# A decoder layer on eight cores: one-column activations behind the last tile of each function, and an earlier wait for the first two output tiles

## The diff under test

ScalarE gets a helper that runs a named function on one column (128 x 1) into a spare column of `small`, and then waits for that instruction's own semaphore. It is called ahead of the u tiles and behind them in each of the four rounds, behind the last z_a tile, and behind the last attention tile: ten calls. In TensorE's queue the waits ahead of the output tiles are moved into the loop, and ask for 62 of the 64 merge operations for tiles 0 and 1.

```diff
+        a_tl = sem("a_tl")
...
             w.wait_ge(g_cast, o_in[7])
-            w.wait_ge(a_m, 64)
-            w.wait_ge(v_m, 64)
             for t in range(16):
+                w.wait_ge(a_m, 62 if t < 2 else 64)
+                w.wait_ge(v_m, 62 if t < 2 else 64)
                 w.wait_ge(g_add, 28 + t // 4 + 1)
                 w.wait_ge(v_g, t - 3)
...
+            tables = iter(range(1, 99))
+
+            def table(func):
+
+                w.wait_ge(g_const, 3)
+                e.activation(out=small[:, 44:45], in_=onesf[:, 0:1], func=func).then_inc(a_tl, 1)
+                w.wait_ge(a_tl, next(tables))
+
...
                 for tc in range(NT):
                     if 4 * p + tc >= 3:
                         zb_out(4 * p + tc)
+                table(AF.Gelu_apprx_tanh)
                 for tc in range(NT):
                     n = 4 * p + tc
                     w.wait_ge(p_u, n + 1)
...
                     e.activation(out=ub[n % 4], in_=ps[:, 3 + n % 3, :], func=AF.Gelu_apprx_tanh, bias=bm[:, 8 + p:9 + p],
                                  scale=1.0).then_inc(a_u, 1)
+                table(AF.Silu)
...
             w.wait_ge(v_yb, 16)
+            table(AF.Ln)
             for s_ in plan:
...
+            table(AF.Tanh)
             for it in range(32):
```

## The program it belongs to

```python
h = x @ w_in + b_in                       # split: c_q, c_kv, k_pe, z_a, u, v, z_b, g_a, g_b
y_a = mla_attention(c_q, c_kv, k_pe, ...) * silu(z_a)     # 8 heads, causal softmax
y_b = gelu(u) * (tril(w_s) @ layer_norm(gelu(v)) + b_s) * silu(z_b)
merged = sigmoid(g_a) * (y_a @ w_oa) + sigmoid(g_b) * (y_b @ w_ob)
out = layer_norm(alpha * x + merged @ w_out)
```

## Where the time went without the edit

| | before |
|---|---|
| time, median of 3 runs | 726.25 us (725.93 to 726.26) |
| profiled execution: span of the slowest core (6) | 720.0 us |
| spans of all cores | 717.0 to 720.0 us |
| PE busy | 641.7 us (89%) |
| ACT busy | 395.1 us (55%) |
| DVE busy | 412.9 us (57%) |
| POOL busy | 257.8 us (36%) |
| chain that ended last | PE 72%, issue 8%, ACT 7%, DVE 6%, DMA 4% |

### Its profile

One profiled execution on the slowest core, in us unless ns is written; L12 is line 12 of the kernel. 1 busy time (PEld: TensorE's weight loads), 2 busy tenths in 40 slices (PEclk: granted clock), 3 DMA queues, 4 the chain that ended last, 5 costly groups with the idle time before them and its releaser, 6 DMA issues.

```text
span 720.0 us, 11362 instructions; the slowest of 8 cores (717.0 to 720.0 us)
## 1 busy us (share of the span) xinstructions
PE 641.7 (89%) x3150; PEld 286.9 (40%) x3210; DVE 412.9 (57%) x658; ACT 395.1 (55%) x674; POOL 257.8 (36%) x260
## 2 busy tenths in 40 slices
PE   3798979969979978999999999879999999999993
PEld 1343324424434534444444344324444444444441
DVE  5765768733354478888888888602222222223776
ACT  0565774674533378878778788873222222323664
POOL 4654233534540124211111111103444444443986
PEclk9999999979998999999999999999999999999997
DMA  8973034302221000010000000000644444511634
GB/s 262 302 229 103 15 104 104 118 1 63 84 63 56 29 3 1 1 61 1 2 1 1 2 1 1 1 1 1 204 176 147 127 137 122 171 59 30 234 147 176
DMA packets 26637, 60.15 MB, mean 84 GB/s; under 512 B 3152, under 2 KB 14928, under 8 KB 26448
## 3 DMA queue, kind: packets, MB, share of 16 engines
q1 hardware_dynamic: 26144, 58.96, 25.4%
q10 hardware_dynamic: 432, 0.45, 0.3%
HBM read 48.85 MB, written 8.39 MB: 79 GB/s over the span
## 4 chain that ended last, share of the span: by engine, by line
PE 72%; issue 8%; ACT 7%; DVE 6%; DMA 4%; POOL 1%; DVEq 0%; SPq 0%; ACTq 0%; POOLq 0%
PE ps L650 27%; PE ps L884 9%; PE ps L935 8%; PE ps L849 6%; PE ps L897 6%; PE ps L923 4%; PE ps L919 4%; DMA wst<-xTc 3%; ACT tmp L1063 3%; PE ps L665 2%; PE ps L792 2%; ACT ZA L1029 1%; DVE ZA L1228 1%; DVE mx L1278 1%; DMA wst<-w_v 1%
## 5 line engine op out<-in xcount | busy, mean ns | idle before, releaser
L650 PE MATMUL ps<-xTb,wbf 128*128 128x512 bf16 x874 | 206.8, 386 | 13.2 <-DVE ZA L1258 4.2
L1063 ACT ACTIVATE tmp<-ps 128x512 bf16<-128x512 f32 (+1 forms) x320 | 159.2, 531 | 40.5 <-PE ps L884 19.7
L650 PEld LDWEIGHTS ps<-xTb,wbf 128*128 128x128 bf16 x896 | 86.9, 99 | 116.7 <-issue 18.3
L884 PE MATMUL ps<-qT,kT 97*128 97x512 bf16 (+1 forms) x320 | 110.0, 349 | 21.4 <-ACT tmp L1063 16.8
L1278 DVE TENSOR_REDUCE mx<-ps 128x2 f32<-128x1024 f32 x96 | 113.7, 1215 | 4.9 <-PE ps L849 3.4
L897 PE MATMUL ps<-tmp,Vp 128*128 128x512 bf16 (+3 forms) x299 | 96.8, 347 | 0.2
L1302 DVE SCALAR_TENSOR_TENSOR Vp<-Vp,ps 128x512 f32<-128x512 f32 x32 | 22.0, 688 | 126.6 <-PE ps L923 126.6
L849 PE MATMUL ps<-kT,qT 96*128 96x512 bf16 (+2 forms) x320 | 89.1, 347 | 2.8 <-DVE mx L1278 2.0
L600 POOL TENSOR_TENSOR tmp<-tmp,ZA 128x512 f32<-128x512 f32 x16 | 20.2, 1265 | 192.1 <-ACT tmp L1072 192.1
L1282 DVE TENSOR_REDUCE mx<-ps 128x1 f32<-128x128 f32 (+3 forms) x128 | 56.7, 484 | 35.3 <-PE ps L852 34.8
L612 POOL TENSOR_TENSOR kT<-Vp 128x512 bf16<-128x512 f32 x32 | 40.5, 1265 | 82.3 <-DVE Vp L1304 82.3
(11 more groups left out here) (144 smaller groups left out, 867.2 us busy)
## 6 DMA issues: line engine op xcount, KB each, us to landing
wst<-w_g SPq DMA_DIRECT2D x36, 512.0 KB, 4.4
out<-xTb SPq DMA_DIRECT2D x15, 512.0 KB, 2.6
wst<-w_o SPq DMA_DIRECT2D x8, 512.0 KB, 6.3
qT<-x SPq DMA_DIRECT2D x8, 512.0 KB, 5.6
wst<-xTc SPq DMA_DIRECT2D x7, 512.0 KB, 8.4
qT<-xTc SPq DMA_DIRECT2D x6, 512.0 KB, 10.7
wst<-w_v SPq DMA_DIRECT2D x4, 512.0 KB, 5.9
qT<-nmT SPq DMA_DIRECT2D x128, 0.2 KB
```

The lines of the kernel that those rows point to most:

```text
L650: i = e.matmul(dst, lhsT=lhsT[:, dk, :], rhs=xTb[:, dk, ts(tc)], start=dk == 0, stop=dk == 7)
L884: i = e.matmul(ps[:, slot % 2, c0:512], lhsT=kT[0:97, h, j * 128:(j + 1) * 128], rhs=qT[0:97, h, c * 512 + c0:(c + 1) * 512], start=True, ...
L1063: e.activation(out=PT[slot % NP][:, c0:512], in_=ps[:, slot % 2, c0:512], func=AF.Exp, scale=QSCALE).then_inc(a_exp, 1)
```

## Forecast, written ahead of the run

PE was taken to bound the places changed (busy 89%, 72% of the chain). Output tiles 1.7, first Exp 1.0 and round 3 0.3, less 0.3 in round 0, gave 2.7 us: 726.25 to 723.5 us, range 722.0 to 725.0.

## Measured

Run time went down by 0.76%.

| | before | after |
|---|---|---|
| time, median of 5 runs each | 725.93 us (723.68 to 726.26) | 720.61 us (719.01 to 721.84) |
| ratio after / before | | 0.9924, 95% interval 0.9900 to 0.9947 |
| span of the slowest core in the profiled execution | 720.0 us | 720.0 us |
| spans of all cores | 717.0 to 720.0 us | 714.4 to 720.0 us |
| PE busy | 641.7 us | 650.3 us |

The time fell by 5.3 us between the medians, while both profiled executions have a slowest core of 720.0 us. The slowest of eight cores is a poor measure of so small a change, so the cores are read one by one. The higher PE busy time is not the change's: the trace before has 3150 of PE's 3210 matmuls, the trace after all of them. Executions in which the cores of one die or of both show a clearly lower granted clock and a time some per cent longer are left out throughout.

A forecast was written before the change was run, and what follows sets the result against it.

The forecast's parts named there:

- the earlier start of the output tiles: Output stage: tiles 0 and 1 need not await DVE's last merge operation; PE's whole 1.72 us idle time goes, 1.7 us saved.
- The Exp and Ln table: Attention start: the 1.28 us load between scores and first Exp moves behind the last z_a tile, saving about 1.0 us.
- Round 3: Table load ahead of the last four Gelu tiles, feeding POOL and the DVE work PE awaits 4.21 us; 0.3 us saved.
- POOL and DVE mostly pace that drain: End of round 3: reason for counting only 0.3 us saved of PE's 4.21 us wait for DVE.
- Round 0: ACT is behind and PE waits 2.93 us; the column and its own wait are added, an estimated 0.3 us lost.
- from 726.25 to 723.5 us: Whole kernel: the summed saving of 2.7 us taken off a starting time of 726.25 us.
- The strongest way to the slower side: Attention: columns force more loads between Ln and Exp, two of 1.28 us per head pair, about 760 us; slower 0.03.

## Afterwards

### Why the prediction had the direction and fell short in size

Faster was predicted, by 2.7 us to 723.5 us in a range of 722.0 to 725.0; measured were 720.61 us beside 725.93, a ratio of 0.9924 (0.9900 to 0.9947). The direction held, the time lies below the range. The places are taken in turn, then the step that failed. "The mean core" is the mean span of the eight cores, over all executions: 719.76 us before and 716.57 us after, 3.19 us less. Stretches are measured between fixed PE instructions, on 24 cores with and 24 without the part of the change in question.

The main cause of the gain is the earlier start of the output tiles, 1.87 of the 3.19 us by which the mean core became faster. The prediction took PE's whole idle time of 1.72 us ahead of them off. With only the wait for the output tiles changed every core was 1.87 us faster over the merge and its hand-over (164.18 to 162.31 us), and the kernel took 0.9957 of the time before. The idle time is not quite the whole price of the stop: 0.15 us more went with it.

The Exp and Ln table. The prediction said 1.0 us at the start of the attention, since PE lost 1.03 us there. Measured over 24 cores each, the attention went from 235.04 to 233.98 us, 1.06 less; with the one Ln column alone 233.95 us. The mechanism is right: with the load out of the way the third score matmul comes 1.19 us sooner behind the first. That the mean gain matches to 0.1 us is in part luck. Among cores whose granted clock stood equally long at its lower level (1.2 GHz) the attention is 1.5 to 1.7 us shorter with all ten columns (234.19 to 232.49 us where it never did), and 0.6 us of it is lost again because the cores stood there 5.3 us in place of 3.1 us. Neither was in the prediction, and the cause of neither is shown. The stage still has over 12 us of PE waits for Exp, spread over some 35 places of up to 1.2 us.

Round 3, the last of the four gating rounds, whose Gelu load holds up POOL and DVE. The prediction counted 0.3 us for moving it; it was 0.6 (53.78 to 53.18 us). The step that was short was "POOL and DVE mostly pace that drain". They do, but ScalarE's earlier Gelu also lets POOL and then DVE go earlier: DVE's first product was held until 0.55 us behind POOL's end in every trace and took 1.70 us without the columns of the gating rounds, 1.11 us with them. That it is round 3's Gelu column that does this is read from the traces; no run had it alone, but the mixing stretch up to round 3's own mixing has the same mean (47.3 us) with and without the columns, and with the column ahead of the attention as the only one the product still took 1.70 us and the stretch's lowest value stayed at 53.23 us, where with all columns it was 52.64.

Round 0, the first, where ScalarE is behind and the column stands in PE's way. The prediction counted 0.3 us lost for the column and the wait for its own semaphore, and it was 0.45: 0.20 us for the column and 0.26 us for the wait. Without that column PE's wait went from 3.39 us back to 2.93 us.

By these the sum is 1.87 + 1.06 + 0.60 - 0.45 = 3.1 us where the prediction had 2.7, and the mean core of all executions fell by 3.19 us. So the sum over the places was nearly right; what failed is the last step, "from 726.25 to 723.5 us". It took the three executions of the kernel before as its level, and it took the metric for one core's time, with the spread among the cores put at no change. Over 49 executions the kernel before averages 724.24 us, from 721.86 to 727.01; only 7 of them reach 725.9, and all three of the first did. The profile before showed this: its slowest core had 720.0 us, and the time lies about 1.55 us (1.50 to 1.68) above the slowest span in every execution whose spans are on hand, so the profiled execution would have been near 721.6 us, 4.4 to 4.7 us below the three beside it. From 724.24 us the same 2.7 us lead to 721.5, already below the range. The changed kernel's mean is 720.27 us; of the 1.3 us between, 0.5 are the mean core's 3.19 in place of 2.7, and 0.8 are the spread. Why the first three executions lay so high, by chance or by something in that session, is not shown.

The spread among the cores: the slowest lay 2.93 us above the mean core before and 2.15 us after, 0.78 us less with an interval of 0.2 to 1.4. No term of the prediction spoke of it. Its cause is not shown. What is shown is how a core falls behind: it starts late (its first v matmul lies between 107 and 112 us in both kernels), or it works the first 36 us of the attention at a granted clock of 0.91 in place of 1.00 and needs 236.1 us for the attention in place of 234.2. Fewer stops of PE did not make such stretches rarer: the granted clock over all cores and executions is 0.977 in both kernels, and in the attention the lower level was held longer with the columns, as said above.

The strongest way to the slower side, more table loads between Ln and Exp, did not occur: one load serves the attention in the changed kernel too, and a core makes 14 loads in both. (Its price was also added up too low: two loads of 1.28 us for each of 16 pairs are 41 us, and end near 765 us, not 760.) The Trainium skill, page "ScalarE: Activation LUTs", section "Table sets: the hidden batching unit", names one set that holds both functions, and the trace agrees. The section "What ACT_TABLE_LOAD costs" of the same page of the Trainium skill gives 1283 ns for the load and about 1380 ns for a drain with it. The loads here take 1283 ns. The drain is not in the traces, and there the measurement decides: in round 0 of the kernel before (core 1) the load begins 0.02 us behind the gate's last tile and the Gelu tile 0.01 us behind the load, and taking the load out of PE's way brought the third score matmul forward by 1.19 us, not by 2.7.

### What to carry to other kernels

A table load is worth moving only where PE waits behind it: of ten columns the one ahead of the attention gave about 1.1 us, the ones of the last gating round 0.6 us, that of the first round cost 0.45 us, and the others showed nothing clear of the scatter in their own stages. Place such a column where the engine is idle anyway, and not behind a back-to-back tile. Where alternating buffers are handed from one stage to the next, the last stage's full wait may be needed only by the later buffers; taking it apart gave the whole stop back here, 1.87 us, on every core alike. And when the metric is the slowest of many cores, compare stretches between fixed instructions on all cores before the times: they showed 1.87 us to the hundredth, where five runs of one kernel's time scatter by 2.6 to 2.8 us. Where a stretch depends on the clock, compare cores with equal time at the lower level: a mean of 1.06 us hid a gain of 1.5 to 1.7 us and a loss of 0.6 us.

### What the runs showed of the hardware

The length of a stretch without outside disturbance repeats to 0.01 us over eight cores and two chips (the merge, 164.18 us). The attention does not: without the columns it took 234.2, 235.0 or 236.1 us, to 0.15 us, on all 24 cores read, with 0, 3.4 or 6.8 us at the lower clock level, so a microsecond there cost 0.2 to 0.3 us. With the columns the steps are 232.5, 233.5, 234.4 and 235.5 us for 0, 3.4, 6.8 and 10.2 us. A DVE product with two SBUF inputs that met POOL products took 1.70 or 1.11 us in place of 0.68 us, and ended 0.55 us behind POOL's on all 64 cores read. One column on ScalarE with a wait for its own semaphore costs 0.46 us ahead of the next tile, of which 0.20 us are the instruction.
